# First block in five pieces, convolution end in halves, last scalings in pairs: three places of a two-block transformer kernel rearranged

### Which function is being tuned?

```python
h = concat([meta, x], axis=1)                                   # 272 x 1024
f = swiglu(rms_norm(h, g_pre), w_gu, w_down)                    # w_gu: 1024 x 5632
h = h + 0.5 * rms_norm(f, g_post)
hn = rms_norm(h, ln_mix)
b, c, xt = split(hn @ w_in, 3)                                  # w_in: 1024 x 3072
u = causal_conv3(c * xt, conv_w)
h = h + rms_norm((b * u) @ w_out, ln_mix_post)                  # w_out: 1024 x 1024
...                                                             # more ffn, attention, a second model block
return rmsnorm(h, final_norm)                                   # 256 x 1024
```

### What does the change do?

Opening: the first weight block and `h` come in five pieces of 1, 1, 2, 2 and 2 chunks; the block's tiles are laid out on the host so that each piece is contiguous; the first two pieces of `h` stay on ScalarE's queue, the others go to SyncE's, between the weight pieces. Eight matmuls on `ones` are put ahead of everything on TensorE. Squares of `h` are made after all the `x_hi`: three on VectorE, five on ScalarE after the second block's `w_hi`. The second block lands and is rounded in two halves, and TensorE does its group of squares in the middle of the last products. Convolution: the second block of `conv_out` is split in halves, woven between the last chunk's steps; the next-to-last output chunk of `conv_out` is taken out after the first half of the last block. Close: ScalarE multiplies seven chunks by the gain while the last products run; VectorE then multiplies pairs of chunks by the root, and five stores alternate between two queues.

```diff
-PIECES = 4
+PIECES = ((0, 1), (1, 2), (2, 4), (4, 6), (6, 8))
# SyncE
-                    for q in range(PIECES):
+                    for q in range(len(PIECES)):
                         sp.dma_start(piece(w_raw[0], q), piece(w[name][0, :, :], q)).then_inc(piece_landed[q], 16)
-                    for i in range(1, RAW):
+                        if q >= 2:
+                            sp.dma_start(*h_piece(q)).then_inc(h_landed[q], 16)
+                    sp.dma_start(w_raw[1][:, 0:KD * P], w[name][1, :, 0:KD * P]).then_inc(half_landed, 16)
+                    sp.dma_start(w_raw[1][:, KD * P:2 * KD * P], w[name][1, :, KD * P:2 * KD * P]).then_inc(landed[1], 16)
+                    for i in range(2, RAW):
...
-            for k in range(KD):
-                sp.wait_ge(out_ready, k + 1)
-                sp.dma_start(out[k * P:(k + 1) * P, :], fx[:, k, META:T]).then_inc(stored, 16)
+        OUT_PIECES = ((0, 2), (2, 4), (4, 6), (6, 7), (7, 8))
+            for i in (0, 2, 4):                     # i in (1, 3) on ScalarE's queue
+                sp.wait_ge(out_ready, i + 1)
+                sp.dma_start(*out_piece(i)).then_inc(stored, 16)
# ScalarE
-                    if q < 7:
+                    if 0 < q < 7:
                         h_square(q, k, c0)
                 if q == 0:
-                    second_hi(0)
+                    second_hi_halves()              # w_hi[1] in two ACTIVATEs of 1024 columns
+                    for k in range(FIRST_SQUARES, KD):
+                        h_square(0, k, c0)
...
                 for s in range(per):
                     m = (count - 1) * per + s
+                    if s < per - 1:
+                        act.wait_ge(conv_half, 1)
+                    else:
+                        act.wait_ge(block_used, n0 + count)
                     take_out(u, m, m % 4, c0, gain)
...
                 def step(i, j, last=False):
-                    if not last and i > 0:
+                    if last:
+                        out_hi_half(0)
+                    elif i > 0:
                         next_hi("conv_in", TRI_N, i, j)
                     act.wait_ge(cv_u_ready, i + (1 + CV_CREDIT))
                     act.activation(cv_a[:, :], cv_u[:, 0:T], ACT.Copy, ...)
+                    if last:
+                        out_hi_half(1)
                     act.wait_ge(cv_y_ready, i + 1)
                     act.activation(y_hi[:, i, :], cv_y[:, :], ACT.Copy).then_inc(cv_hi_ready, 1)
-                    if last:
-                        next_hi("conv_in", TRI_N, i, j)
...
+                if m == KD - 1:
+                    act.wait_ge(h_sq_grouped, 9)
+                    for k in range(KD - 1):
+                        g = COL["final_norm"] + k
+                        act.activation(fx[:, k, META:T], h[:, k, META:T], ACT.Copy, scale=par[:, g:g + 1]).then_inc(final_gained, 1)
# VectorE
+                if q == 0:
+                    third_lo(f, name, 0)
                 copy_groups(q, c0)
...
                     dve.tensor_tensor(cv_u[:, 2:T + 2], cv_c[:, :], ps[:, b + 2, 0:T], ALU.mult).then_inc(cv_u_ready, 1)
+                    if last:
+                        out_lo_half(0)
...
                     dve.tensor_tensor(cv_y[:, :], cv_a[:, :], cv_b[:, :], ALU.mult).then_inc(cv_y_ready, 1)
+                    if last:
+                        out_lo_half(1)
                     dve.wait_ge(cv_hi_ready, i + 1)
                     dve.tensor_tensor(y_lo[:, i, :], ...)
-                    if last:
-                        next_lo("conv_in", TRI_N, i, j)
...
+            for k in range(FIRST_SQUARES):
+                dve.tensor_tensor(fx[:, k, :], h[:, k, :], h[:, k, :], ALU.mult).then_inc(h_sq_ready, 1)
...
-            for k in range(KD):
-                g = COL["final_norm"] + k
-                dve.scalar_tensor_tensor(out=fx[:, k, META:T], in0=h[:, k, META:T], scalar=par[:, g:g + 1],
-                                         in1=rstd[:, META:T], op0=ALU.mult, op1=ALU.mult).then_inc(out_ready, 1)
+            dve.wait_ge(final_gained, KD - 1)
+            for a, b in OUT_PIECES[:-1]:
+                dve.tensor_tensor(fx[:, a:b, META:T], fx[:, a:b, META:T],
+                                  rstd[:, META:T].unsqueeze(1).broadcast_to([P, b - a, SEQ]), ALU.mult).then_inc(out_ready, 1)
+            k = KD - 1                              # chunk 7 as before
# TensorE
+            for _ in range(8):
+                pe.matmul(ps[:, 0, 0:P], ones[:, :], ones[:, :], start=True, stop=True)
...
+            def second_block_in_halves(outs):
+                for s, o in enumerate(outs):
+                    pe.wait_ge(hi_ready if s else second_hi_half, 2 if s else 1)
+                    for k in range(KD):
+                        cols = slice((s * KD + k) * P, (s * KD + k + 1) * P)
+                        pe.matmul(o, w_hi[1][:, cols], x_hi[:, k, :], start=k == 0, stop=False)
+                        pe.matmul(o, w_hi[1][:, cols], x_lo[:, k, :], start=False, stop=False)
+                split_ready(0, 1)
+                for s, o in enumerate(outs):
+                    if s == 1:
+                        group_squares(0, 0)
+                    for k in range(KD):
+                        cols = slice((s * KD + k) * P, (s * KD + k + 1) * P)
+                        mm = pe.matmul(o, w_lo[1][:, cols], x_hi[:, k, :], start=False, stop=k == KD - 1)
+                mm.then_inc(block_used, 1)
+                sum_groups(0, 0)
```

More of the change, by code:

```diff
@@ L274, in two_blocks @@
         par_loaded, consts_loaded = sem("par_loaded"), sem("consts_loaded")
-        h_landed = [sem(f"h_landed{i}") for i in range(PIECES)]
-        piece_landed = [sem(f"piece_landed{i}") for i in range(PIECES - 1)] + [landed[0]]
+        h_landed = [sem(f"h_landed{i}") for i in range(len(PIECES))]
+        piece_landed = [sem(f"piece_landed{i}") for i in range(len(PIECES) - 1)] + [landed[0]]
         piece_hi, piece_lo = sem("piece_hi"), sem("piece_lo")
+        half_landed, second_hi_half = sem("half_landed"), sem("second_hi_half")
         ones_ready, eps_ready = sem("ones_ready"), sem("eps_ready")
@@ L297, in two_blocks @@
             sem("cv_hi_ready"), sem("cv_lo_ready"))
+        left_hi_ready, conv_half = sem("left_hi_ready"), sem("conv_half")
         tabs_loaded, k_zeroed, part_done, part_copied = (
@@ L324, in two_blocks @@
             sem("d_pt_ready"), sem("d_o_done"), sem("mixed"))
-        out_ready, stored = sem("out_ready"), sem("stored")
+        final_gained, out_ready, stored = sem("final_gained"), sem("out_ready"), sem("stored")
         GU_CREDIT, F_CREDIT, CV_CREDIT = 4, 4, 2
@@ L341, in two_blocks @@
         AHEAD = 4
+        FIRST_SQUARES = 3
         SCORE_BANK, TURN_BANK, D_OUT_BANK = 2, 4, 5
@@ L356, in piece, with h_piece, out_piece @@
         def piece(tile_, q):
-            cols = KD * P // PIECES
-            return tile_[:, 0:2 * KD * P].rearrange("p (s c) -> p s c", s=2)[:, :, q * cols:(q + 1) * cols]
+            a, b = PIECES[q]
+            return tile_[:, 2 * P * a:2 * P * b]
+        def h_piece(q):
+            a, b = PIECES[q]
+            return h[:, a:b, :], h_in[:, a:b, :]
+        OUT_PIECES = ((0, 2), (2, 4), (4, 6), (6, 7), (7, 8))
+        def out_piece(i):
+            a, b = OUT_PIECES[i]
+            return out[a * P:b * P, :].rearrange("(k p) s -> p k s", p=P), fx[:, a:b, META:T]
         def first_col(u):
@@ L425, in _ @@
                     loop(sp, count, load)
-            for k in range(KD):
-                sp.wait_ge(out_ready, k + 1)
-                sp.dma_start(out[k * P:(k + 1) * P, :], fx[:, k, META:T]).then_inc(stored, 16)
-            sp.wait_ge(stored, 16 * KD)
+            for i in (0, 2, 4):
+                sp.wait_ge(out_ready, i + 1)
+                sp.dma_start(*out_piece(i)).then_inc(stored, 16)
+            sp.wait_ge(stored, 16 * len(OUT_PIECES))
         @block.gpsimd
@@ L490, in first_hi @@
                 act.activation(piece(w_hi[0], q), piece(w_raw[0], q), ACT.Copy)\
-                   .then_inc(piece_hi if q < PIECES - 1 else hi_ready, 1)
+                   .then_inc(piece_hi if q < len(PIECES) - 1 else hi_ready, 1)
             def next_hi(name, count, i, j):
@@ L505, in second_hi, with second_hi_halves @@
                 split_hi(n, n % 4, WIDTH[n])
+            def second_hi_halves():
+                for s in range(2):
+                    cols = slice(s * KD * P, (s + 1) * KD * P)
+                    act.wait_ge(landed[1] if s else half_landed, 16)
+                    act.activation(w_hi[1][:, cols], w_raw[1][:, cols], ACT.Copy).then_inc(hi_ready if s else second_hi_half, 1)
             def root(s, c0, bank, summed, count):
@@ L532, in pre_parts @@
                     if q == 0:
-                        if k % (KD // PIECES) == 0:
-                            first_hi(k // (KD // PIECES))
-                            act.wait_ge(h_landed[k // (KD // PIECES)], 16)
+                        for i, (a, b) in enumerate(PIECES):
```

(87 more changed lines are left out.)

### What did one profiled run look like?

The page is one execution under the profiler, slowest core; times in us unless marked ns, Lnnn a source line. Parts: engine busy times, 40 slices in busy tenths (PEclk is TensorE's granted clock), DMA queues, the critical chain, the costliest instruction groups (busy, mean ns, idle before and its releaser), DMA issues.

```text
span 1387.5 us, 26659 instructions
## 1 busy us (share of the span) xinstructions
PE 1357.3 (98%) x11002; PEld 1331.1 (96%) x11002; DVE 887.5 (64%) x1306; ACT 649.0 (47%) x918; POOL 13.5 (1%) x27
## 2 busy tenths in 40 slices
PE   7999999999999999999999999999999999999997
PEld 7999999999999999999999998999999999899997
DVE  6666548757666547666548987866645667777543
ACT  5443435446434435443536656544445545544332
POOL 0000000000000000000000000000001000000000
PEclk9999999999999999999999999999999999999999
DMA  7555543334545533555542323455655513455550
GB/s 285 180 180 196 200 181 137 137 127 148 180 162 207 204 127 121 183 173 198 204 181 106 122 92 119 144 189 183 224 187 194 198 62 122 143 185 188 182 183 31
DMA packets 30829, 227.67 MB, mean 164 GB/s; under 512 B 3520, under 2 KB 5888, under 8 KB 6816
## 3 DMA queue, kind: packets, MB, share of 16 engines
q1 hardware_dynamic: 29312, 223.56, 45.2%
q0 software_dynamic: 720, 1.82, 0.4%
q10 hardware_dynamic: 720, 1.19, 0.2%
HBM read 225.49 MB, written 1.06 MB: 163 GB/s over the span
## 4 chain that ended last, share of the span: by engine, by line
PE 92%; DVE 4%; ACT 3%; issue 1%; DMA 0%; DVEq 0%; ACTq 0%
PE ps L1580 26%; PE ps L1582 26%; PE ps L1581 26%; ACT w_hi L485 2%; PE ps L1626 1%; PE ps L1621 1%; PE ps L1622 1%; PE ps L1655 1%; DVE w_lo L920 1%; PE ps L1646 1%; PE ps L1644 1%; PE ps L1596 1%; PE ps L1812 1%; PE ps L1790 1%; PE ps L1833 0%
## 5 line engine op out<-in xcount | busy, mean ns | idle before, releaser
L920 DVE TENSOR_TENSOR w_lo<-w_raw,w_hi 128x2048 fp32r<-128x2048 f32 (+2 forms) x175 | 445.9, 2548 | 214.2 <-ACT w_hi L485 214.1
L485 ACT ACTIVATE w_hi<-w_raw 128x2048 fp32r<-128x2048 f32 (+2 forms) x181 | 387.8, 2142 | 388.3 <-PE ps L1582 372.4
L1580 PE MATMUL ps<-x_hi,w_hi 128*128 128x272 f32 (+1 forms) x1952 | 561.3, 288 | 0.3 <-DVE w_lo L977 0.2
L1582 PE MATMUL ps<-x_hi,w_lo 128*128 128x272 f32 (+1 forms) x1952 | 558.6, 286 | 0.0
L1581 PE MATMUL ps<-x_lo,w_hi 128*128 128x272 f32 (+1 forms) x1952 | 557.0, 285 | 0.0
L1580 PEld LDWEIGHTS ps<-x_hi,w_hi 128*128 128x128 f32 x1952 | 367.9, 188 | 4.8 <-issue 4.0
L1582 PEld LDWEIGHTS ps<-x_hi,w_lo 128*128 128x128 f32 x1952 | 368.0, 188 | 0.0
L1581 PEld LDWEIGHTS ps<-x_lo,w_hi 128*128 128x128 f32 x1952 | 367.5, 188 | 0.1
L1580 PE MATMUL ps<-hid_hi,w_hi 128*128 128x272 f32 (+1 forms) x960 | 274.3, 286 | 0.2 <-DVE w_lo L920 0.2
L1582 PE MATMUL ps<-hid_hi,w_lo 128*128 128x272 f32 (+1 forms) x960 | 273.6, 285 | 0.0
L1581 PE MATMUL ps<-hid_lo,w_hi 128*128 128x272 f32 (+1 forms) x960 | 272.8, 284 | 0.0
(11 more groups left out here) (292 smaller groups left out, 1395.4 us busy)
## 6 DMA issues: line engine op xcount, KB each, us to landing
w_raw<-w_gu SPq DMA_DIRECT2D x87, 1024.0 KB, 4.9
w_raw<-w_dn SPq DMA_DIRECT2D x32, 1408.0 KB, 6.2
w_raw<-w_ff SPq DMA_DIRECT2D x32, 1024.0 KB, 4.9
w_raw<-w_conv_in SPq DMA_DIRECT2D x8, 1536.0 KB, 6.3
w_raw<-w_qkv SPq DMA_DIRECT2D x8, 1536.0 KB, 6.2
w_raw<-w_mix_in SPq DMA_DIRECT2D x8, 1536.0 KB, 6.6
w_raw<-w_conv_out SPq DMA_DIRECT2D x4, 1024.0 KB, 4.9
w_raw<-w_attn_out SPq DMA_DIRECT2D x4, 1024.0 KB, 4.8
```

The costliest lines, as they stand in the source:

```text
L485: act.activation(w_hi[j % SPLIT][:, 0:width], w_raw[j][:, 0:width], ACT.Copy).then_inc(hi_ready, 1)
L920: dve.tensor_tensor(w_lo[j % SPLIT][:, 0:width], w_raw[j][:, 0:width], w_hi[j % SPLIT][:, 0:width].bitcast(F32), ALU.subtract).then_inc(lo ...
L1580: pe.matmul(out_ap, w_hi[slot][:, cols], hi(k), start=first, stop=False)
L1582: mm = pe.matmul(out_ap, w_lo[slot][:, cols], hi(k), start=False, stop=last)
```

### How fast was the old version?

| what | value |
|---|---|
| median of three runs | 1389.45 us (1389.3 to 1390.25) |
| profiled execution, its own time | 1389.23 us |
| its span in the trace | 1387.5 us |
| TensorE matmul busy | 1357.3 us (98%) |
| VectorE busy | 887.5 us (64%) |
| ScalarE busy | 649.0 us (47%) |
| share of TensorE in the chain that ended last | 92% |
| DMA moved | 227.67 MB, mean 164 GB/s |

### What was expected?

TensorE (98% busy) was taken to bound the kernel, leaving only gaps, slow start and tail to win: 2.4 + 1.6 + 1.0 + 0.9 = 5.9 us, so 1383.6 us, range 1382.2 to 1385.4.

### Faster or slower?

New time over old: 0.9968, so close to no change.

The changed kernel takes 1385.75 us (median of 13 executions, 1382.18 to 1387.75) against 1389.44 us before (13 executions, 1387.8 to 1391.81). The ratio is 0.9968, with a 95% interval of 0.9961 to 0.9975, so 3.5 to 5.4 us are gained (3.7 by the two medians, 4.4 by the ratio).

A forecast was written before the change was run, and what follows sets the result against it.

The forecast's parts named there:

- The largest term, the opening: Opening: third block starts near 20.4 us instead of 22.83, 2.4 us gained; half if TensorE still starts cold.
- TensorE's wait of 1.93 us for the second output block's split: Convolution end: early split in halves removes the wait but makes a new one of some 0.4; 1.6 us gained.
- The sum of squares behind conv_out: End of conv_out: chunk 6 taken out during the last half block shortens the wait; 1.0 us gained.
- The first failed step: Opening: eight matmuls on `ones` should end TensorE's slow stretch before the data is there.
- The second failed step: Opening: with squares off ScalarE's row, VectorE is the limit, four times 1.65 us; first block ends near 12.5.
- strongest way to the other side: Opening and convolution: late `h` slips splits some 4 us, halves delay `y_lo` by their saving; 1390.5 us, slower 0.01.
- The close: Close: pair scalings and stores on two queues put the last issue near 1384.2 instead of 1385.2; 0.9 us gained.

### Why the sum came near, and where it was wrong

The time was forecast at 1383.6 us in a range of 1382.2 to 1385.4, from four gains: 2.4 us in the opening, 1.6 and 1.0 at the end of the convolution, 0.9 in the close. Measured were 1385.75 us, a gain of 3.7 by the medians and 3.5 to 5.4 by the interval, against 5.9 forecast. The direction held. The median is just above the range; the ratio of 0.9968, taken from the forecast's base of 1389.45 us, gives 1385.0, within it. The convolution came out as forecast and the close nearly so. The largest term, the opening, is missing in the traces, and that the total still came near is partly luck: the traces account for 3.4 us only, less than the ratio's 4.4, and falls of the clock far from the change move single executions by as much as the missing term.

**The main cause of the gain is the convolution's end.** With only the convolution's end and the close changed, the kernel took 1384.96 us against 1390.07 (ratio 0.9961, 0.9948 to 0.9975), as much as the whole change; with only the opening changed it took 1388.69 (ratio 0.9991, 0.9980 to 1.0002). From the start of the last convolution chunk to the root behind conv_out it took 28.50 or 28.51 us in both traces with the old code and 25.77 or 25.78 in all six with the new: 2.73 us, against 2.6 forecast. TensorE's wait of 1.93 us for the second output block's split became one of 0.3 us for the last `y_lo`, because the block is split in halves between the last chunk's steps: 1.7 us, 1.6 forecast. The sum of squares behind conv_out gave another 1.0 us, as forecast, since the sum over the first seven chunks stood ready when the last product ended. The convolution was not changed alone in any run; its share is read from these stretches. TensorE is busy nearly everywhere behind this place, and the lead of 2.2 us was still there 400 us later (a sum of squares at 729.35 us against 731.58). From the root to the last residual the kernel before took 1058.98 us, and the one with the convolution's end and the close changed 1058.90, so nothing was given back.

**The opening shows no gain, and two steps of that term failed.** 2.4 us were forecast, and half of that should TensorE still start slow. The third weight block started at 22.83 and 23.10 us in two traces of the old opening, and at 22.85 to 23.28 in three of the new one with eight products on `ones` or none; with twelve it started at 22.75, and at 22.60 with `h` on the other queue as well. The interval of the opening alone still leaves room for up to 2.8 us, so the times do not exclude a gain; the traces show none.

The first failed step: the forecast said that eight products on `ones` would end the slow stretch before the data is there. In the profiled execution they ended at 4.86 us with the clock still low (no record shorter than 421 ns, where 274 is reached once it is up). TensorE stood 0.98 us, and its products came 0.227 us apart until past 12 us. With the opening alone changed, the clock rose during the last of the eight and the first chunk's products were fast, but after 1.65 us of idleness the following ones were slow again until 11.1 us. Without the eight products the ratio to the kernel before was 0.9973 (0.9962 to 0.9984), with them 0.9968 (0.9961 to 0.9975): no difference that these times can show.

The second failed step: the forecast said that VectorE would be the limit and the first block end near 12.5 us. Once the clock is up, the traces show the landings as the limit. With twelve products in place of eight, the real products were fast, and TensorE still waited 1.42 us for the second chunk, whose `h` had not landed; the second block started at 14.71 us. With the same twelve and the later loads held back it was 13.88, the third started at 21.93, and there ScalarE waited 1.18 and 0.70 us for `h`. Smaller first pieces had ScalarE start at 4.57 instead of 5.28 us, but it then stood for the next piece. The first two blocks, `h` and the parameters are 3.3 MB (three times 1.05 to 1.1, and 0.08); the trace of the changed kernel moved 2.2 MB up to 10 us and then 375 to 444 GB/s, so they are there only around 13 us, and the second half of the second block was awaited until 14.03 us. Before the change the same bytes hid behind 8 us of ScalarE's splits and squares. Taking the squares away removed work that would for the most part have been waiting time; this is read from the traces and was not tested by itself. The price of the low clock is read from runs with the same landings (last `x_hi` from 11.47 to 11.54 us): the second block starts 1.0 to 1.5 us later where the clock is low to 11.5 us or beyond. From there to the third block it takes 7.9 to 8.1 us in each trace; 7.9 were forecast.

The forecast's strongest way to the other side was that the pieces of `h` land late behind weight pieces in one queue and every later split slips by some 4 us; its time of 1390.5 us was not added up from parts. Late they were, but the third block started at most 0.5 us later than before, and the `y_lo` delayed by the halves cost 0.3 us. Neither holding back the later loads nor moving all of `h` to the other queue brought the last piece of `h` earlier than 11.47 us. The Trainium skill, DMA: Bandwidth & Descriptors, section on queues, rings and completion order, says that a DMA engine consumes the descriptors of one ring in order and takes turns between the queues. By that rule, loads behind `h` in the same queue are not taken up ahead of it. The last `x_hi` at 11.47 us with the later loads held, against 11.49, 11.54 and 11.65 with nothing held, agrees; a fourth trace with nothing held had it at 12.30. Why these starts differ by 0.8 us between executions, and so what makes `h` late, stays open.

**The close gained 0.67 us, 0.9 were forecast.** The forecast took the last issue as what sets the end. The last issue did come 1.31 us earlier, but the stores, three of them of twice the size, landed in 2.3 to 2.4 us, before in 1.9. They now run at 355 GB/s together, with the DMA engines fully busy (share 1.04), before at 266 and 0.77, one issue every 0.475 us. The mis-sized part is the landing, 0.4 to 0.6 us. In the six traces with the new close the gain is 0.5 to 0.7 us.

**What no term held is the clock far from the change.** TensorE stands 1.8 us in the last mixer in both kernels. In the profiled execution of the changed kernel the clock was granted at 0.50 behind it and 1.5 us were lost; in that of before it stayed at 1.00 there. At the attention's end, near 840 us, the clock fell in the profiled executions of before and of the change and in three more, and not in the three with twelve products on `ones` (granted 1.00 from 836 to 846 us). Whether those products have to do with it, one trace of each cannot tell. Such falls at 1.5 to 2 us each, present or not, are part of a spread of 4 to 6 us between executions of one kernel, and so the gain is known only to 3.5 to 5.4 us. Whether the change makes them rarer was not tried; the gain with the convolution's end and the close alone, 5.1 us by the medians where the trace accounts for 3.4, leaves room for it.

### What carries over to other kernels?

Price an opening by the bytes that must land before each step, and only then by the splits: work taken off an engine that merely covers a transfer buys nothing. Products that only keep TensorE busy buy nothing if they end before the clock is up, and when it rises varies from one trace to the next: eight ended too early in one of two traces, and after twelve the clock was up from the first or second real product on in three of three. Even then the late data has to be there: a wait of 1.65 us lost the clock again in one trace, one of 1.42 us did not in another. Where one engine's last chunk stands ahead of a large split, cut the split and weave it between the chunk's steps: that was 1.7 us for a new wait of 0.3.

### What did the runs show of the hardware?

In the profiled execution of the changed kernel the column of the granted clock reads 1.00 from 0 to 12 us, while products of 272 columns came 0.227 us apart in place of 0.125. There the slow clock, the lower of 1.2 and 2.4 GHz by that spacing, is seen from the durations alone. Once the clock had been up, the same column did show a fall: 0.50 at 1180 us, and 0.50 from 8 to 11 us in the run with the opening alone.

A short pause can be followed by the low clock, and need not be. With the clock up, pauses of 0.90 and 1.42 us left it up; after one of 1.65 us the products were slow again for 2.9 us (8.28 to 11.14). In the last mixer a pause of 1.8 us was followed by 1.2 GHz in one traced execution and by 2.4 GHz in the seven others. The Trainium skill, TensorE: Matmul & The Clock Gate, section on the clock gate, warns that the number of slow products at a start varies between executions of one kernel. The traces agree: twelve products on `ones`, started at 1.08 us each time, took 4.59, 5.12 and 5.49 us in three runs, and in the last no record was shorter than 421 ns, so all of them were slow.

Store issues on SyncE's queue took 0.475 us each (3.80 for eight). Five stores on two queues, three of 256 KB and two of 128 KB, landed later one by one (2.3 to 2.4 us in place of 1.9 for 128 KB each), but moved at 355 GB/s together in place of 266.
